# Decode attention: one round of interleaved page work taken out of the loop over sequences

## The edit

Only TensorE's order of calls is changed, in the middle of a turn. Before, four rounds had one quarter of page turning, a score and one quarter of products each (three of them two `turn_keys` as well), and two more rounds had two quarters of each. Now the first round takes two quarters of each, and the last score stands in the round that turns the next unit's pages. The orders of ScalarE, VectorE and SyncE stay as they were.

```diff
                 mix(0, 2)
                 mix(0, 3)
-                for q in range(4):
-                    if q < 3:
-                        turn_keys(2 * q + 4)
-                        turn_keys(2 * q + 5)
+                turn_keys(4)
+                turn_keys(5)
+                turn_pages(2, 0)
+                turn_pages(2, 1)
+                score(1)
+                mix(1, 0)
+                mix(1, 1)
+                for q in range(2, 4):
+                    turn_keys(2 * q + 2)
+                    turn_keys(2 * q + 3)
                     turn_pages(2, q)
-                    score(q + 1)
+                    score(q)
                     mix(1, q)
-                for q in range(0, 4, 2):
-                    turn_pages(3, q)
-                    turn_pages(3, q + 1)
-                    mix(2, q)
-                    mix(2, q + 1)
+                turn_pages(3, 0)
+                turn_pages(3, 1)
+                score(4)
+                mix(2, 0)
+                mix(2, 1)
+                turn_pages(3, 2)
+                turn_pages(3, 3)
+                mix(2, 2)
+                mix(2, 3)
                 turn_probabilities(0)
```

## The program it belongs to

```python
def nsa_sample(q, gates, qpos, kv_cmp, kv_slc, kv_win, past_kv, cmp_w1, cmp_pe, cmp_w2):
    past_cmp, past_slc, win_buf = past_kv            # 2048 past rows, in 16 pages of 128
    full_cmp = jnp.concatenate([past_cmp, kv_cmp], axis=1)
    full_slc = jnp.concatenate([past_slc, kv_slc], axis=1)
    win = jnp.concatenate([win_buf, kv_win], axis=1)
    ...
    out = nsa_block(q, gates, qpos, compress(full_cmp, cmp_w1, cmp_pe, cmp_w2), to_blocks(full_slc), win, win_pos)

def compress(kv, w1, pe, w2):                        # blocks of 32 rows at stride 16 -> one row
    first = jnp.einsum('bnskgd,ksde->bnkge', seg[:, :-1], w1[:, :CMP_STRIDE])
    second = jnp.einsum('bnskgd,ksde->bnkge', seg[:, 1:], w1[:, CMP_STRIDE:])
    hid = jax.nn.gelu(first + second + pe_bias[:, None, :])
    return jnp.einsum('bnkge,kef->bnkgf', hid, w2)

def nsa_block(...):
    # compressed branch: p_c = softmax(q k_c), o_c = p_c v_c, importance of blocks from p_c
    # selected branch:   top 16 blocks, softmax(q k) over them, o_s
    # window branch:     softmax over the last 512 rows, o_w
    o = g[..., 0:1] * o_c + g[..., 1:2] * o_s + g[..., 2:3] * o_w
```

## Where the time went without the edit

| what | value |
| --- | --- |
| median of 3 runs | 1917.64 us (1915.08 to 1918.59) |
| the profiled execution's own time | 1916.11 us |
| its span | 1914.4 us |
| TensorE busy, 897 to 940 us (about one turn of the loop) | 41.62 of 43.00 us |
| VectorE busy, same stretch | 22.42 us |
| ScalarE busy, same stretch | 20.29 us |
| TensorE idle before `turn_keys` until keys had landed, whole span | 5.3 us in 6 waits |

### One profiled run, no edit

One profiled execution on the slowest core, in us unless ns is written; L12 is line 12 of the kernel. 1 busy time (PEld: TensorE's weight loads), 2 busy tenths in 40 slices (PEclk: granted clock), 3 DMA queues, 4 the chain that ended last, 5 costly groups with the idle time before them and its releaser, 6 DMA issues. The chain is left out here.

```text
span 1914.4 us, 35889 instructions
## 1 busy us (share of the span) xinstructions
PE 1744.3 (91%) x13471; PEld 1382.6 (72%) x13471; DVE 908.6 (47%) x1955; ACT 707.8 (37%) x1311; POOL 115.2 (6%) x258
## 2 busy tenths in 40 slices
PE   5999998896997988889999997999996999998998
PEld 2787455454776555568888885999974999997776
DVE  2320344557335777625555553522255444455454
ACT  2322021143211666624444444422142455555342
POOL 0000000000002000011222100000000111110000
PEclk8899999998998999989999997899997999998999
DMA  8554111373611320065666654222141233332122
GB/s 315 180 188 178 44 51 59 116 241 104 179 69 41 141 88 1 1 199 183 218 216 218 221 160 132 89 89 89 45 149 45 67 88 88 88 88 97 61 102 74
DMA packets 190513, 229.65 MB, mean 120 GB/s; under 512 B 22743, under 2 KB 143516, under 8 KB 190115
## 3 DMA queue, kind: packets, MB, share of 16 engines
q1 hardware_dynamic: 181454, 198.92, 32.0%
q0 software_dynamic: 8960, 29.37, 4.7%
HBM read 212.72 MB, written 23.85 MB: 124 GB/s over the span
## 5 line engine op out<-in xcount | busy, mean ns | idle before, releaser
L227 PE MATMUL ps<-h_high,up_split_weights 128*128 128x272 f32 x1408 | 235.9, 290 | 6.5 <-DVE h_low L215 6.5
L227 PEld LDWEIGHTS ps<-h_high,up_split_weights 128*128 128x128 f32 x1408 | 199.8, 190 | 6.6 <-issue 6.6
L227 PE MATMUL ps<-h_low,up_split_weights 128*128 128x272 f32 x704 | 146.0, 289 | 0.0
L1963 PE MATMUL ps<-dc_segments_fm,cmp_w_sb 64*128 64x128 f32 x2048 | 139.5, 280 | 0.3 <-DVE dc_segments_fm L2002 0.3
L1963 PEld LDWEIGHTS ps<-dc_segments_fm,cmp_w_sb 64*128 64x128 f32 x2048 | 122.5, 187 | 18.6 <-issue 18.6
L2975 PE MATMUL ps<-ffn_out_split_weights,ffn_out_split_lhs 128*128 128x512 f32 x528 | 127.9, 401 | 1.5 <-DVE ffn_out_split_lhs L3042 1.5
L2975 PEld LDWEIGHTS ps<-ffn_out_split_weights,ffn_out_split_lhs 128*128 128x128 f32 x528 | 99.9, 191 | 35.3 <-issue 9.2
L227 PEld LDWEIGHTS ps<-h_low,up_split_weights 128*128 128x128 f32 x704 | 111.6, 190 | 0.0
L227 PE MATMUL ps<-h_high,branches_split_weights 128*128 128x272 f32 x512 | 89.7, 296 | 7.1 <-DVE h_low L215 7.1
L2056 POOL DMA_DIRECT2D weights<-in_cache_cmp_kv x112 | 60.2, 538 | 433.3 <-issue 433.3
L1947 PE MATMUL ps<-ident_sb,weights 128*128 128x128 f32 x512 | 82.7, 298 | 2.8 <-ACTq L2576 2.5
(11 more groups left out here) (543 smaller groups left out, 3476.8 us busy)
## 6 DMA issues: line engine op xcount, KB each, us to landing
slc_pages<-in_cache_slc_kv SPq DMA_DIRECT2D x256, 128.0 KB, 2.3
weights<-in_cache_cmp_kv POOLq DMA_DIRECT2D x112, 256.0 KB, 3.8
weights<-in_w_in SPq DMA_DIRECT2D x13, 2048.0 KB, 8.6
weights<-in_w_up SPq DMA_DIRECT2D x44, 512.0 KB, 4.5
ada_rest_weights<-in_w_ada SPq DMA_DIRECT2D x16, 1024.0 KB, 7.7
mlstm_fm_then_residual<-in_state_C SPq DMA_DIRECT2D x8, 1024.0 KB, 6.2
out_s_C<-c_new SPq DMA_DIRECT2D x8, 1024.0 KB, 9.1
win_rows<-in_cache_win_kv SPq DMA_DIRECT2D x16, 512.0 KB, 4.3
```

The source lines that it names most:

```text
L227: last = pe.matmul(out(half), a[:, k, c0:c0 + P], b[:, k, half * HALF:(half + 1) * HALF], start=k == 0 and n == 0, stop=k == KT - 1 and n ...
L1963: last = pe.matmul(out[:, :, self.wide * h:self.wide * (h + 1)], s.w1[AD * o:AD * (o + 1), kv, at].rearrange("p a e -> p (a e)"), self.xt[ ...
```

## A guess before measuring

The prediction took the next keys' load, released by the tenth turning, to bind each turn: 0.53 + 1.09 - 0.26 = 1.36 us later, 7 x 1.36 = 9.5 us slower, copy stalls mostly in parallel, giving 1927.0 us, range 1921.5 to 1932.0 us.

## Measured

The kernel now needs 0.54% more time.

| | kernel before | changed kernel |
| --- | --- | --- |
| median, 6 runs each | 1917.57 us (1915.08 to 1918.59) | 1928.21 us (1922.77 to 1931.15) |
| ratio to before | | 1.0054, 95% interval 1.0038 to 1.0070 |
| span of the profiled execution | 1914.4 us | 1927.2 us |
| seven turns of the loop, first `turn_keys` to first `turn_keys` | 305.72 us (855.39 to 1161.11) | 316.67 us (856.38 to 1173.05) |
| mean of a turn | 43.67 us | 45.24 us |

The kernel is 0.54% slower, and 10.95 of the 12.8 us between the two profiled spans lie in the seven turns. The last sequence, whose order is the old one, is no part of them. A turn of some 42 us, as told above, is one at full clock; the mean is 43.67 us.

A forecast was written before the change was run, and what follows sets the result against it.

The forecast's parts named there:

- The keys' path: Tenth turning of keys lets SyncE issue the next sequence's keys, which the next turn awaits; said to bind already.
- 0.53 + 1.09 - 0.26 = 1.36 us: Delay of the tenth turning: a quarter of pages plus one of products put ahead, less the saving from joining.
- the issuing doesn't shrink: SyncE's sixteen page issues take 18.12 us at SyncE's own pace, expected to stay so.
- 7 x 1.36 = 9.5 us: Predicted slowdown: seven of eight sequences hand on to a next, each with keys and next turn 1.36 us later.
- one wait of 0.69 us: Wait of the next turn's first transpose, at 941.83, for a key load; taken as sign that this path binds.
- The saved alternation: On TensorE, joining two runs of sixteen products into one of thirty-two saves one alternation, about 0.26 us.
- the forecast's other side: Keys' wait doesn't move with turnings, copies in time: only 7 x 0.3 us saved, about 1915.5 us; chance of faster 0.07.
- The 0.26 us that the forecast took for the joined products: Saving on TensorE from thirty-two products in one run, 2.06 us, against two runs of sixteen, 1.16 us each.
- The copies' path: Last score's mask, maximum, exponent and scaling stand before VectorE page copies that TensorE awaits; about a microsecond stall per turn.
- about a microsecond per turn: Expected TensorE stall near the turn's end, waiting for VectorE page copies behind the last score's work.
- mostly in parallel: The TensorE stall of about a microsecond was expected to lie mostly beside the keys' path, not on top.
- the forecast's 1.8 us: Estimate of how much later the last score comes, from the same terms as the tenth turning's delay.

## Afterwards

### Why the forecast held, and which term was off

The forecast was 1927.0 us, within 1921.5 to 1932.0, slower with a chance of 0.84. Measured were 1928.21 us, against 1917.57 us before.

**The main cause.** The loop closes over two paths that take turns in ending last, and the change made both longer. One leads from the tenth turning of keys through the load of the next keys to the next turn: the change starts that load 1.33 us later in a turn. The other is TensorE's own work in a turn: it grew by 2.08 us, because TensorE waits for three page copies that VectorE now makes later. The two together are the whole cost as far as the times tell. With the keys issued early and the page copies moved ahead, the changed kernel took 1901.79 us, as much as the kernel before with the keys issued early (1902.32 us). Joining the first round alone, which delays the tenth turning and leaves nearly no waits for page copies, cost 8.6 us (1926.47 against 1917.89 us). Moving the last score alone, which leaves the tenth turning where it was, cost 4.1 us (1921.94 us). Together these are 12.6 us for parts of a change that cost 10.6. Part of the reason is the granted clock: in the profiled executions TensorE's busy time for the work of the seven turns was 6.5 and 3.9 us above the kernel before with the two parts, and 0.9 us above it with the whole change. So neither part's time is the price of its path alone.

**The keys' path, right in its delay.** The forecast said that the tenth turning comes 0.53 + 1.09 - 0.26 = 1.36 us later, that the issuing doesn't shrink, and that this costs 7 x 1.36 = 9.5 us. In two turns at full clock the first key issue stands 19.49 us into the turn before and 20.82 us after, 1.33 us later. The sixteen issues take 18.12 us in both. On average over the seven turns the first issue came 1.10 us later (20.64 to 21.74 us), and from there to the next turn it took 0.47 us more (23.03 to 23.50 us), for which the forecast had no term. As the price of the keys alone the 9.5 us are not confirmed: the part with that delay cost 8.6 us, with about 0.5 us per turn of lower clock in it, and the whole change with the page copies ahead cost 4.8 us.

That the path did bind was seen from one wait of 0.69 us, and the six waits before were 5.3 us in all. Issuing the keys four pages at a time, as soon as their place is free, made the kernel before 14.5 us faster (1902.32 us), more than the waits, since the granted clock rose as well: a turn at full clock went from 42.41 to 41.66 us, and TensorE's busy time in the seven turns fell by 5.3 us. So what TensorE's own path had in hand per turn is what the waits show, 0.62 to 1.30 us.

**The saved alternation, right.** In turns at full clock and without either wait it is 0.36 us per turn (38.39 to 38.03 us); the forecast's other side had 0.3 us. With keys and page copies both early, the changed kernel takes 1901.79 us and the kernel before with early keys 1902.32 us, so that this saving is all that the order itself brings, and at 7 x 0.36 = 2.5 us it isn't to be seen in the times. The 0.26 us that the forecast took for the joined products are a difference of row lengths; from start to start they are 2 x 1.09 less 1.99 us, 0.19 us, which changes its sum by under 0.1 us per turn.

**The copies' path, too small.** The forecast had "about a microsecond per turn", mostly in parallel with the keys. It was 2.08 us per turn net of the saving (from 38.39 to 40.47 us), from three waits. Missed was the copy of the quarter (2, 3). It now is turned ahead of the fourth score, but VectorE still copies it behind the mask of that score, and TensorE waited 0.72 us until it was done. The other two, 0.80 and 0.29 us, come from the last score, which has its mask, its maxima, the exponent and the scaling in front of page copies. That score came later than the forecast's 1.8 us: its mask starts 2.70 us later in the turn, of which 0.72 us is the missed wait. "Mostly in parallel" was half right. With the keys early, nothing runs beside these waits and the change costs 21.8 us by the times; beside the keys' path it costs 10.6. But with the copies moved ahead of the masks and the keys left late the changed kernel took 1921.55 us, some 6 us less of cost than with the waits. So this path, too, had become the longer one or nearly so in some turns: of six turns that had waited 0.62 us or more for their keys, one no longer waits and two wait for 0.23 and 0.26 us. That the total came so close is in part luck. A keys' term of 9.5 us stood for the whole cost, while the runs show a cost that the two paths share, with one term of the sum too small and one missing.

**What isn't settled.** The two kernels that have only the keys' delay differ. With the first round joined and the last score in its old place the cost is 8.6 us, with the whole change and page copies ahead 4.8 us. In their traces the keys needed 23.01 and 22.15 us from the first issue to the next turn, and the first key issue stands alike (22.49 and 22.31 us into the turn). The pages for compression are loaded in the same time (a median of 3.6 us in both), but what makes the keys land 0.9 us sooner was not isolated. TensorE's clock differs too (302.04 and 296.99 us busy in the seven turns), and what lowers it at the head of some turns is open. Nor does the loop account for everything: in the two profiles with early keys it is 17.3 us longer with the change (295.65 and 312.92 us), and the times differ by 21.8 us. Of the 17.3 us, 7 x 2.08 = 14.6 us are the longer path, and the rest goes with a lower clock (TensorE busy for 290.28 and 295.47 us). Outside the seven turns, where nothing was changed, the eight profiled spans hold 1602.3 to 1610.5 us; so single profiles differ by up to 8 us for reasons that are not the loop's.

### What to carry to other kernels

A busy engine can still be paced by a load that its own order releases: look for the instruction that frees the buffer, count its place in the turn, and treat each move of work ahead of it as a delay of the next turn. When one engine's order is changed, walk the in-order list of each engine that serves it, since a result that comes late blocks everything listed behind it, also copies whose input has long been there. Before pricing several delays in one loop, find how much the second path has in hand. The waits at the place where the paths meet tell it: here 0.62 to 1.30 us per turn, less than the 2.08 us by which the change made that path longer. Freeing the first path tests it, but its gain can hold more than the waits, here a higher clock.

### What the runs showed of the hardware

The granted clock of a turn fell also without a wait at its head. In the kernel before with early keys no turn waits for keys; stretches of two turns (the stretch, its length, busy time on TensorE with its weight loads, VectorE, ScalarE and GpSimd, granted clock, DMA share, GB/s):

```profile
978.36:1020.02 41.66, 40.89 (x557) 34.21 (x551) 22.23 (x68) 19.85 (x36) 8.61 (x16) 1.00 0.71 228
1061.68:1104.79 43.11, 42.34 (x554) 35.82 (x551) 22.14 (x68) 20.00 (x36) 8.61 (x16) 0.96 0.69 221
```

The same work took 1.45 us longer at 0.96 than at 1.00, as much as the delay that was looked for. So single turns were compared only with turns of the same clock. The Trainium skill, in "TensorE: Matmul & The Clock Gate", part 1, says that the clock gate's events in a trace name two levels only, half and full. The trace is in line with it, with 0.50 at the head of a turn and 1.00 in whole turns; means such as 0.96 hold both.

A load's landing was longer where the DMA engines were busier. In the turn of before, the sixteen key pages issued between 918 and 939 us landed in a median of 3.1 us, at a mean DMA share of 0.74; the sixteen value pages of the same size, issued between 938.4 and 960 us, landed in 2.1 us, at 0.64. In the changed kernel it was 3.0 us at 0.72 (1059 to 1080 us) and 2.3 us at 0.62 (1080 to 1102 us). The Trainium skill, in "DMA: Bandwidth & Descriptors", section "Latency and other measured facts", says that a lighter load of the memory makes the fixed cost smaller; these numbers agree, though no run here varied the load by itself. The share doesn't tell the whole: from the end of SyncE's last key issue to the next turn it was 3.5 us before (938.29 to 941.83) at 0.94, and 4.4 us after (1079.03 to 1083.41) at 0.90.
